# Packing head pairs onto 128 partitions in a latent-attention layer

**Profile.** One profiled execution on the slowest core, in us unless ns is written; L12 is line 12 of the kernel. 1 busy time (PEld: TensorE's weight loads), 2 busy tenths in 40 slices (PEclk: granted clock), 3 DMA queues, 4 the chain that ended last, 5 costly groups with the idle time before them and its releaser, 6 DMA issues.

```text
span 4294.4 us, 43981 instructions; the slowest of 8 cores (4263.2 to 4294.4 us)
## 1 busy us (share of the span) xinstructions
PE 3021.5 (70%) x13165; PEld 1217.7 (28%) x13165; DVE 1103.8 (26%) x2309; ACT 1631.9 (38%) x3252; POOL 372.4 (9%) x441
## 2 busy tenths in 40 slices
PE   4357776668855686778955777778865579677787
PEld 1123332233421332222421332222331224222233
DVE  3422124102134222311134222411214321511121
ACT  5543133412145413452145422564215531366521
POOL 0000110010200011000200011000020002000002
PEclk7567876556966787765966887887786679788768
DMA  4335762023942576102942576101692259200158
GB/s 64 39 41 66 93 66 37 1 32 58 110 91 40 79 99 70 21 10 36 130 91 37 76 96 78 22 1 23 91 133 39 40 74 138 43 1 1 15 80 102
DMA packets 418784, 253.73 MB, mean 59 GB/s; under 512 B 201062, under 2 KB 412054, under 8 KB 418492
## 3 DMA queue, kind: packets, MB, share of 16 engines
q0 software_dynamic: 406928, 229.34, 42.4%
q1 hardware_dynamic: 11628, 21.58, 1.5%
HBM read 468.28 MB, written 11.91 MB: 112 GB/s over the span
## 4 chain that ended last, share of the span: by engine, by line
PE 56%; ACT 16%; DVE 10%; issue 9%; DMA 7%; POOL 0%; ACTq 0%; DVEq 0%; SPq 0%; POOLq 0%
PE ps_pb L215 50%; PE ps_pacc L215 4%; ACT sb_PT L224 4%; DMA sb_wslot<-ffn_wd 4%; DMA sb_wslot<-ffn_wu 2%; ACT sb_tf2p L224 2%; ACT sb_F2p L224 2%; DVE sb_hTp L233 2%; ACT sb_rstdp L224 1%; ACT sb_tb0p L224 1%; ACT sb_tb1p L224 1%; DVE sb_tf1p L226 1%; PE ps_pb L217 1%; DVE sb_B1p L226 1%; DVE sb_tf0p L226 1%
## 5 line engine op out<-in xcount | busy, mean ns | idle before, releaser
L215 PE MATMUL ps_pb<-sb_uTp,sb_wslot 128*128 128x512 bf16 (+1 forms) x4448 | 1086.2, 405 | 116.6 <-DMA sb_wslot<-ffn_wu 30.0
L215 PEld LDWEIGHTS ps_pb<-sb_uTp,sb_wslot 128*128 128x128 bf16 (+1 forms) x4448 | 462.6, 106 | 732.2 <-issue 295.9
L224 ACT ACTIVATE sb_PT<-ps_pb 128x512 bf16<-128x512 f32 (+3 forms) x673 | 331.6, 525 | 254.2 <-PE ps_pb L215 244.7
L236 ACT ACTIVATE sb_F2p<-ps_pb 128x512 f32<-128x512 f32 (+1 forms) x198 | 116.0, 595 | 810.0 <-PE ps_pb L215 737.4
L215 PE MATMUL ps_pb<-sb_B1p,sb_wslot 128*128 128x512 bf16 x1408 | 333.4, 398 | 64.1 <-DMA sb_wslot<-ffn_wd 63.4
L215 PE MATMUL ps_pacc<-sb_PT,sb_Vp 128*65 128x512 bf16 (+3 forms) x640 | 253.2, 403 | 137.5 <-DVE sb_PT L244 74.8
L215 PE MATMUL ps_pb<-sb_B2p,sb_wslot 64*128 64x512 bf16 (+1 forms) x1024 | 331.2, 503 | 2.8 <-DVE sb_B2p L226 2.8
L226 DVE TENSOR_TENSOR sb_tf0p<-sb_F2p,sb_rstdp 128x512 f32<-128x512 f32 x64 | 44.0, 687 | 878.6 <-ACT sb_rstdp L224 646.1
L215 PE MATMUL ps_pb<-sb_B1p,sb_KT 96*128 96x512 bf16 (+3 forms) x640 | 259.5, 424 | 0.0
L215 PEld LDWEIGHTS ps_pb<-sb_B1p,sb_wslot 128*128 128x128 bf16 x1408 | 140.3, 102 | 250.5 <-issue 107.7
L215 PE MATMUL ps_pb<-sb_B1p,sb_diag 128*128 128x512 bf16 x128 | 59.7, 619 | 202.1 <-DVE sb_diag L229 202.1
(11 more groups left out here) (328 smaller groups left out, 3321.9 us busy)
## 6 DMA issues: line engine op xcount, KB each, us to landing
sb_wslot<-w_in_ab POOLq DMA_DIRECT2D x40, 1024.0 KB, 10.4
sb_wslot<-ffn_wg POOLq DMA_DIRECT2D x40, 1024.0 KB, 10.2
sb_wslot<-ffn_wu POOLq DMA_DIRECT2D x40, 1024.0 KB, 10.0
sb_wslot<-ffn_wd POOLq DMA_DIRECT2D x128, 256.0 KB, 7.6
sb_wslot<-w_out_ab POOLq DMA_DIRECT2D x32, 512.0 KB, 8.1
sb_wslot<-ffn_wd POOLq DMA_DIRECT2D x64, 192.0 KB, 9.5
sb_F2p<-xp SPq DMA_DIRECT2D x16, 512.0 KB, 7.8
sb_wslot<-w_out_c POOLq DMA_DIRECT2D x16, 512.0 KB, 6.2
```

What stands on the lines that cost most here:

```text
L215: P.op("pe", lambda e: e.matmul(out, lhsT=lhsT, rhs=rhs, start=st, stop=sp, skip_group_check=skip), reads=reads, writes=[ps])
L224: P.op("act", lambda e: e.activation(out=out, in_=in_, func=func, **kw), reads=reads, writes=writes)
L236: P.op("act", lambda e: e.activation(out=out, in_=in_, func=AF.Copy), reads=reads, writes=writes)
```

**Old kernel.**

- time, median of 3 runs: 4288.06 us (4287.41 to 4300.65)
- the profiled execution's own time: 4295.94 us
- its span on the slowest core: 4294.4 us
- TensorE busy: 3021.5 us (70%), 13165 matmuls
- ScalarE busy: 1631.9 us (38%)
- VectorE busy: 1103.8 us (26%)
- chain that ended last: TensorE 56%, ScalarE 16%, VectorE 10%, issue 9%, DMA 7%
- mean granted TensorE clock, 8 cores: 0.748 to 0.752

**Reference program.**

```python
k_nope = jnp.einsum('bsc,chd->bhsd', ckv, w_uk)
v = jnp.einsum('bsc,chd->bhsd', ckv, w_uv)
s = (einsum(q_nope, k_nope) + einsum(q_pe, kpe)) * SM_SCALE
s = jnp.where(key_chunk[None, :] <= q_chunk[:, None], s, -jnp.inf)   # chunks of 64
p = jax.nn.softmax(s, axis=-1)
o = jnp.einsum('bhqk,bhkd->bqhd', p, v)
y = o.reshape(Bn, L, 16 * 64) @ w_out
```

**Patch.** The PV matmul takes the values of both heads of a pair as 128 columns, and each head keeps the 64 rows of its own. A second matmul for each key tile, with a 128x128 matrix of ones, puts the sums on all 128 partitions of another accumulator; so the matmul that spread them and the copy of the output are gone, and VectorE reads both operands from where they are. The even head of a pair lies on partitions 0 to 63 of `B2`, the odd one on 64 to 127, and the output projection takes 8 chunks of 128 rows. During the prompt's attention three banks of PSUM rotate, where there were five, and four are accumulators, where there were two. The values' copy out of PSUM is one instruction of 128 columns a tile, where it was two of 64.

```diff
@@ -244,13 +244,14 @@
         P.op(eng, lambda e: e.memset(ap, val), writes=writes)
     def DMA(eng, out, in_, reads, writes, sem):
         P.op(eng, lambda e: e.dma_start(out=out, in_=in_), reads=reads, writes=writes, dma_sem=sem)
-    NROT = 5
-    banks = [P.psum("pb%d" % i, [128, 512], F32) for i in range(NROT)]
-    acc = [P.psum("pacc%d" % i, [128, 512], F32) for i in range(2)]
+    allb = [P.psum("pb%d" % i, [128, 512], F32) for i in range(7)]
+    acc = [allb[5], allb[6]]
     psb = P.psum("psb", [128, 1024], BF16)
     rot = [0]
+    rot_n = [5]
+
     def ps_next():
-        b = banks[rot[0] % NROT]
+        b = allb[rot[0] % rot_n[0]]
         rot[0] += 1
         return b
     ident = P.sbuf("ident", [128, 128], F32)
@@ -832,6 +833,8 @@
         Tn = c.T
         nkb = g + 1
         nkt = 4 * (g + 1)
+        rot_n[0] = 3
+        Vp4 = Vp.t[:, 0:2048].rearrange("p (k m) -> p k m", m=128)
         for hp in range(8):
             for hh in range(2):
                 h = hp * 2 + hh
@@ -848,13 +851,11 @@
                     for cc in range(2):
                         MM(ps, ps[:, kk * 128:(kk + 1) * 128], ckvnb.t[:, cc * 2048 + kt * 128: cc * 2048 + (kt + 1) * 128],
                            wuv[:, cc, hp * 128:(hp + 1) * 128], cc == 0, cc == 1, [suv, (ckvnb, kt // 4)])
-                for hh in range(2):
-                    CP("act" if hh == 0 else "dve",
-                       Vp.t[:, :].rearrange("p (k h d) -> p k h d", h=2, d=65)[:, k4 * 4:(k4 + 1) * 4, hh, 0:64],
-                       ps[:, :].rearrange("p (k h d) -> p k h d", h=2, d=64)[:, :, hh, :], [ps], [(Vp, k4)])
+                CP("dve" if k4 % 2 == 0 else "act", Vp4[:, k4 * 4:(k4 + 1) * 4, :], ps[:, :].rearrange("p (k m) -> p k m", m=128), [ps], [(Vp, k4)])
             for hh in range(2):
                 h = hp * 2 + hh
-                po = acc[hh]
+                po = allb[3 + 2 * hh]
+                pss = allb[4 + 2 * hh]
 
                 def s_exp(kt):
                     qlo = max(0, kt - 4 * g) * 128
@@ -872,16 +873,14 @@
                     pt, qlo, nq = nxt
                     if kt + 1 < nkt:
                         nxt = s_exp(kt + 1)
-                    MM(po, po[0:65, qlo:Tn], Vp.t[:, (kt * 2 + hh) * 65:(kt * 2 + hh) * 65 + 65], pt[:, 0:nq], kt == 0, kt == nkt - 1,
-                       [(Vp, kt // 4), pt], skip=True)
-                rl = c.tf[2]
-                ACT(rl[64:65, :], po[64:65, 0:Tn], AF.Ln, [po], [rl])
-                ACT(rl[64:65, :], rl[64:65, :], AF.Exp, [rl], [rl], scale=-1.0)
-                pbk = ps_next()
-                MM(pbk, pbk[0:64, 0:Tn], ones_f[64:65, 0:64], rl[64:65, :], True, True, [ones_f, rl])
-                osb = c.tf[3 + hh]
-                CP("act", osb[0:64, :], po[0:64, 0:Tn], [po], [osb])
-                TT("dve", c.B2.t[0:64, h * Tn:(h + 1) * Tn], osb[0:64, :], pbk[0:64, 0:Tn], OP.mult, [osb, pbk], [(c.B2, h)])
+                    MM(po, po[:, qlo:Tn], Vp4[:, kt, :], pt[:, 0:nq], kt == 0, kt == nkt - 1, [(Vp, kt // 4), pt], skip=True)
+                    MM(pss, pss[:, qlo:Tn], ones_bf[:, :], pt[:, 0:nq], kt == 0, kt == nkt - 1, [ones_bf, pt], skip=True)
+                r0 = hh * 64
+                rl = c.tf[2 + hh]
+                ACT(rl[r0:r0 + 64, :], pss[r0:r0 + 64, 0:Tn], AF.Ln, [pss], [rl])
+                ACT(rl[r0:r0 + 64, :], rl[r0:r0 + 64, :], AF.Exp, [rl], [rl], scale=-1.0)
+                TT("dve", c.B2.t[r0:r0 + 64, hp * Tn:(hp + 1) * Tn], po[r0:r0 + 64, 0:Tn], rl[r0:r0 + 64, :], OP.mult, [po, rl], [(c.B2, hp)])
+        rot_n[0] = 5
     def mla_attn_sample(c, suk, wuk, suv, wuv):
         Tn = c.T
         skt, wkt = wload(w_ukT[:, :], 64, 1, 4096)
@@ -933,20 +932,23 @@
             TT("dve", c.olatn.t[:, cc * 256:(cc + 1) * 256], olat[:, cc * 256:(cc + 1) * 256], rs.t[:, 0:256], OP.mult, [olat, rs], [c.olatn])
         ps = ps_next()
         for h in range(16):
+            hp = h // 2
             for cc in range(2):
-                MM(ps, ps[0:64, h * 16:(h + 1) * 16], wuv[:, cc, h * 64:(h + 1) * 64], c.olatn.t[:, cc * 256 + h * 16: cc * 256 + (h + 1) * 16],
+                MM(ps, ps[:, h * 16:(h + 1) * 16], wuv[:, cc, hp * 128:(hp + 1) * 128], c.olatn.t[:, cc * 256 + h * 16: cc * 256 + (h + 1) * 16],
                    cc == 0, cc == 1, [suv, c.olatn])
-        CP("act", c.B2.t[0:64, 0:256], ps[0:64, 0:256], [ps], [c.B2])
+        for hh in range(2):
+            CP("act", c.B2.t[hh * 64:(hh + 1) * 64, 0:128].rearrange("p (k t) -> p k t", t=16),
+               ps[hh * 64:(hh + 1) * 64, 0:256].rearrange("p (k h t) -> p k h t", h=2, t=16)[:, :, hh, :], [ps], [c.B2])
     def mla_out(ctxs):
         for blk in range(4):
-            so_, wo_ = wload(w_out_c[:, blk * 256:(blk + 1) * 256], 64, 16, 256)
+            so_, wo_ = wload(w_out_c[:, blk * 256:(blk + 1) * 256], 128, 8, 256)
             for c in ctxs:
                 Tn = c.T
                 for dl in range(2):
                     dc = blk * 2 + dl
                     ps = ps_next()
-                    for h in range(16):
-                        MM(ps, ps[:, 0:Tn], wo_[0:64, h, dl * 128:(dl + 1) * 128], c.B2.t[0:64, h * Tn:(h + 1) * Tn], h == 0, h == 15, [so_, c.B2])
+                    for hp in range(8):
+                        MM(ps, ps[:, 0:Tn], wo_[:, hp, dl * 128:(dl + 1) * 128], c.B2.t[:, hp * Tn:(hp + 1) * Tn], hp == 0, hp == 7, [so_, c.B2])
                     CP("act", c.F2.t[:, dc * Tn:(dc + 1) * Tn], ps[:, 0:Tn], [ps], [c.F2])
         for c in ctxs:
             postnorm_add(c, "mix_post1")
```

**Outcome.** Change in run time: -6.3%.

The changed kernel takes 4031.94 us, median of 10 runs, against 4293.49 us for the kernel before, also 10 runs: 261.6 us less, a ratio of 0.937 (95% interval 0.9339 to 0.9401). The profiled execution took 4027.95 us, with a span of 4026.4 us on the slowest core.

A forecast was written before the change was run, and what follows sets the result against it. TensorE was taken to set the pace in the prompt's latent attention and output projection. From 4288 us, minus 136 (projection), minus 180 (head tails), plus 96 (loop) gave 4068 us, range 3990 to 4150.

The forecast's parts named there:

- the three terms: Output projection 136 us saved, idle ends of heads 180 us saved, added matmuls in the key-tile loop 96 us back.
- Projection: Output projection after the prompt's attention: half the matmuls, full rows perhaps bringing full clock; 34 us saved four times, 136 us.
- The wait at the fourth weight block: Output projection: some wait for the fourth weight block, as only three fit, taken off the 27 to 41 us saved.
- Tails: End of each head: without broadcast and copy the next scores start at once; 2.8 us for 64 heads, 180 us saved.
- Loop: Key-tile loop of the prompt's attention: a second matmul per tile costs 0.15 us over 640 tiles, 96 us back.
- no idle tails should raise it: Last group's attention, mean clock 0.83: heads without idle ends should raise the clock; no size of its own given.
- The way to slower: Added sums hold the clock at 0.50 throughout the attention, tiles cost about 316 us more: 4316 us; slower, chance 0.06.

**Why the prediction was right, and 36 us too high.**

The direction was right, and 4032 us lies in the range of 3990 to 4150 us; the likeliest time, 4068 us, was 36 us too high. That it came so near is partly luck: the three terms together were some 78 us short of what their stages gave, and stages that the change leaves alone took about 33 us of that back.

**Main cause.** The kernel is faster because the output projection runs half the matmuls at nearly twice the clock (156 us less in four groups), and because TensorE no longer waits for a logarithm and an exponential and then spreads their row with fp32 matmuls before it starts the next head's scores (the ends of the heads took 182 us less; with the old end put back alone, the attention takes 208 us more). The added matmuls of sums cost some of that: the loops over the key tiles took 40 us more.

**Projection: right, and a little small.** I forecast 34 us a group, between 27 us for the count alone and 41 us with the full clock. It gave 39 us: 54.8 to 15.7 us, with the clock from 0.50 to 0.90. At the old clock 64 matmuls would have taken 27.4 us (half of 54.77 us), so in groups 2 to 4 some 27 us come from the count and 11 or 12 us from the clock. With 64 rows put back alone, the stage took 54 us at 0.51 again, although the attention just ahead ran at 0.97. The wait at the fourth weight block that I allowed for was small: on the slowest core TensorE stood 0.62 us before that block in group 2 and 0.71 us in groups 3 and 4, which the profile puts down to ScalarE's copy just ahead; in group 1 the second block kept TensorE waiting 3.25 us.

**Tails: right in mechanism and in size.** I forecast 2.8 us for each of 64 heads, 180 us. From the start of a head's last PV to the next head's first, the sum fell by 182 us. Inside a pair that is 2.5 us a head (79 us over 32 gaps); between pairs it is 3.4 us (96 us over 28 gaps), where the building of the next keys ran at the higher clock too. Putting the old end back cost more, 208 us, because the clock then falls again, to 0.57, 0.76, 0.85 and 0.89, and the loops, unchanged, take 35 us more.

**Loop: right mechanism, far too large a size.** I forecast 0.15 us for 640 tiles, 96 us, mixing 0.11 us at the full clock with up to 0.43 us at the low one. At the full clock two tiles went from 1.43 to 1.65 us, 0.11 us a tile as forecast. But the loops together took only 40 us more, 0.06 us a tile, since they ran at a higher clock than before. With the old end and its lower clock put back, the same loops took 75 us more than before, 0.12 us a tile.

**The step that failed** is that the clock of the attention was named and not priced. I wrote that no idle tails should raise it, and then summed the loop with a mixture that suits the old clock. It rose from 0.55, 0.67, 0.81 and 0.83 to 0.77, 0.95, 0.98 and 0.97 (median of the cores), and the attention fell by 143 us, the 182 us of the heads' ends less the 40 us of the loops, where tails less loop had given 84 us.

**The way to slower did not happen, but half of it is real.** I feared that the sums would hold the clock at 0.50 through the attention. They do not: with the sums left out in all tiles but a head's first, the clock is lower (0.59 against 0.77 in the first group, 0.94 against 0.98 in the third). But with the sums and the old end of a head the attention takes 982 us, against 917 us before. Packing the heads without shortening the tail would have made this stage slower.

**Open.** Stages that the diff leaves alone were about 33 us longer in the profile after. They were about 45 us shorter again with the old end of the head put back and about 30 us shorter with the sums left out, though one of these attentions is longer and the other shorter than the changed one, so it does not follow the attention's length. About half of each difference is waiting for transfers: in these stages TensorE stood idle until a DMA landed for 133 us before, 148 us after, 119 us with the old end and 131 us without the sums (median of the cores). The part ahead of the first attention, which the change cannot reach, took 677 us before and 683 us after, but the cores of either run lie between 671 and 690 us there. Why the transfers came later was not tried. What the single copy of the values and the fewer rotating banks did was not tried either.

**On the clock.** With no idle between them, 128 matmuls of 64 rows ran for 54 us at a granted clock of 0.50 to 0.51, the 1.2 GHz level, right behind a stage at 0.97, while 64 matmuls of 128 rows ran at 0.90. The Trainium skill, in "TensorE: Matmul & The Clock Gate", section "Part 1: The HAM clock gate", says that "the default state is throttled, and activity releases the throttle". The ends of the heads agree with that (0.95 with the short end, 0.76 with the old one, in the second group); the projection with 64 rows does not, since it never idled, and there the measurement decides.

**What to carry to other kernels.**

Read the granted clock of each stage before costing its matmuls: a stage that is busy throughout and still stands at 0.50 can gain more from full rows than the count says, here 39 us of 55 us where the count gives 27 us. A short serial chain on other engines at the end of every head costs TensorE its idle time and then slower matmuls after it: here 177 us at the ends and 35 us in the loops, when the old end was put back. An added matmul in the loop, 40 us in all, was worth buying to be rid of it. When two parts of a change pull in opposite ways, put each back alone, and look in the trace where the time went, for leaving a part out can move another (without the sums, 38 of the 80 us went at the heads' ends): here the packing of PV with its sums would have been a loss in its own stage (982 us against 917 us) without the shorter tail.

**What the runs showed of the hardware.**

A change between stationary matrices of 128 and of 64 columns cost TensorE time. With 64 columns in PV and sums and 128 in the scores, at the full clock and without idle, the step from sums to scores took 0.31 us and from scores to PV 0.35 us, against 0.22 us between two matmuls of 64 columns, all with 512 moving columns: 0.09 and 0.13 us a change. The Trainium skill, in "TensorEngine Tiling (Array Packing)", section "Key Properties", says that changing the tiling mode drains TensorE; the longer steps agree with that.

In the kernel before, the fp32 matmuls that spread one row over 64 partitions took 1.94 us a pair at a granted clock of 0.50 and 1.04 us at 1.00, behind the same wait of 1.55 us, so this small operation nearly doubled its price at the lower clock (the first line is from the end of group 2's attention, the second from the end of group 3's):

```profile
1941.01 1.94 PE L215 MATMUL ps_pb<-sb_tf2p,sb_ones_f 1*64 1x512 f32 x2 [1.55 <-ACT sb_tf2p L224]
...
2968.64 1.04 PE L215 MATMUL ps_pb<-sb_tf2p,sb_ones_f 1*64 1x512 f32 x2 [1.55 <-ACT sb_tf2p L224]
```
